# Expert rows gathered as separate U and V transfers, each into a ring of its own

### What does this kernel compute?

```python
def peer_mixer(h, w_q, keys_1, keys_2, u_tab, v_tab):
    ...
    experts = (e1 * PEER_N_KEYS + e2).reshape(t, PEER_HEADS * PEER_TOPK)      # t x 128
    gates = jax.nn.softmax(sc, axis=-1).reshape(t, PEER_HEADS * PEER_TOPK)
    nblk = t // PEER_TOKEN_BLOCK                                              # 4 blocks of 128

    def expert_block(args):
        hb, eb, gb = args
        a = jax.nn.gelu(jnp.einsum('td,ted->te', hb, u_tab[eb]).astype(jnp.float32), approximate=False)
        w = (gb * a).astype(hb.dtype)
        return jnp.einsum('te,ted->td', w, v_tab[eb])
    ...
x = x + gate2[:, None, :] * peer_mixer(h2, ...)
# then rms_norm, and a second block: two kinds of attention and a gated feed-forward layer
```

### What does the change do?

U and V rows are fetched from two tables by two indirect DMAs of 4 KB a partition. The U rows go into a ring of eight tiles and the V rows into one of ten, so the rings take 72 KB a partition together, as the nine joined slots did. GpSimd asks for the U rows of slot n and then for the V rows of slot n - 4. A U tile is free once its dot product is done; a V tile once its slot has been added, waited for in pairs. TensorE (and VectorE for its own slots) now waits for the V rows before it uses them. Two neighbouring V tiles share one semaphore. The joined table, made on the host outside the timed part, is gone.

```diff
-    G, DIAGS, HG = 2, 4, 4
+    G, DIAGS, HG, SKEW = 2, 4, 4, 4
...
-        self.ring = K.sb(ctx, "uv_ring", [P, RING, 2 * D])
+        self.u_rows = K.sb(ctx, "u_ring", [P, RU, D])
+        self.v_rows = K.sb(ctx, "v_ring", [P, RV, D])
...
-        self.s_land = [K.sem(f"rows_landed{r}") for r in range(RING)]
+        self.s_land = [K.sem(f"u_rows_landed{r}") for r in range(RU)]
+        self.s_vland = [K.sem(f"v_rows_landed{r}") for r in range(RV // 2)]
...
+    def v_landed(self, n):
+        return self.s_vland[n % self.RV // 2], 32 * (n // self.RV + 1)
...
     def pool(self, pool):
         K = self.K
-        for n in range(self.n):
+
+        def gather(n, rows, table, landed):
             b, s = divmod(n, SLOTS)
-            yield self.at(n - self.RING + 2.5)
-            if self.opens(b, s):
-                pool.wait_ge(self.s_idx, self.upto(b, s // TOPK))
-            if n >= self.RING:
-                pool.wait_ge(*self.added(n - self.RING))
             pool.indirect_dma_start(
-                out=self.ring[:, n % self.RING, :], out_offset=None, in_=K.uv,
+                out=rows, out_offset=None, in_=table,
                 in_offset=bass.IndirectOffsetOnAxis(ap=K.idx[self.blocks[b] % 2][:, s:s + 1], axis=0),
-            ).then_inc(self.s_land[n % self.RING], 16)
+            ).then_inc(landed, 16)
+        for n in range(self.n + self.SKEW):
+            b, s = divmod(n, SLOTS)
+            yield self.at(n - self.RU + 1.5)
+            if n < self.n:
+                if self.opens(b, s):
+                    pool.wait_ge(self.s_idx, self.upto(b, s // TOPK))
+                if n >= self.RU:
+                    pool.wait_ge(self.s_dot, n - self.RU + 1)
+                gather(n, self.u(n), K.u_table, self.s_land[n % self.RU])
+            if n >= self.SKEW:
+                m = n - self.SKEW
+                if m >= self.RV:
+                    pool.wait_ge(*self.added(m - m % 2 - self.RV + 1))
+                    if self.here(m - m % 2 - self.RV + 1):
+                        pool.wait_ge(*self.added(m - m % 2 - self.RV))
+                gather(m, self.v(m), K.v_table, self.s_vland[m % self.RV // 2])
...
             pe.wait_ge(self.s_diag, q + 1)
+            pe.wait_ge(*self.v_landed(n))
             for half in range(2):
                 ins = nc.tensor.matmul(self.bank(half), self.diag[q % self.DIAGS][:, :],
-                                       self.ring[:, n % self.RING, D + 512 * half:D + 512 * half + 512],
+                                       self.v(n)[:, 512 * half:512 * half + 512],
...
-        g = Gather(K, c1, list(range(TB)), x, 0.0, 2.6, (6, 7), 9, 4, 3)
+        g = Gather(K, c1, list(range(TB)), x, 0.0, 2.6, (6, 7), (8, 10), 4, 3)
```

More of the change, by code:

```diff
@@ L1057, in __init__ @@
         self.n = len(blocks) * SLOTS
-        HG, RING = self.HG, ring
-        self.RING, self.share, self.own, self.alone = ring, share, own, own * SLOTS
+        HG, (RU, RV) = self.HG, ring
+        self.RU, self.RV = ring
+        self.share, self.own, self.alone = share, own, own * SLOTS
         if share:
@@ L1094, in at, with u, v @@
         return self.start + self.us * n
+    def u(self, n):
+        return self.u_rows[:, n % self.RU, :]
+    def v(self, n):
+        return self.v_rows[:, n % self.RV, :]
+    def v_landed(self, n):
+        return self.s_vland[n % self.RV // 2], 32 * (n // self.RV + 1)
     def upto(self, r, h):
@@ L1248, in add @@
             b, s = divmod(n, SLOTS)
-            v, x = self.ring[:, n % self.RING, D:2 * D], self.w[:, s:s + 1]
+            v, x = self.v(n), self.w[:, s:s + 1]
             dve.wait_ge(self.s_w, n + 1)
+            dve.wait_ge(*self.v_landed(n))
             if s < self.share:
@@ L1300, in dve @@
                 dve.wait_ge(self.tails[b // 2].s_h, 4)
-            dve.wait_ge(self.s_land[n % self.RING], 16 * (n // self.RING + 1))
-            u = self.ring[:, n % self.RING, 0:D]
+            dve.wait_ge(self.s_land[n % self.RU], 16 * (n // self.RU + 1))
+            u = self.u(n)
             dve.tensor_tensor_reduce(u, u, self.h[b][:, :], 1.0, 0.0, ALU.mult, ALU.add,
@@ L2917, in build @@
         K.s_dram = nc.dram_tensor("s_dram", (TB, P, 2 * PEER_H, P), F32, kind="Internal").ap()
-        K.uv = I["peer_uv"]
+        K.u_table, K.v_table = I["peer_u"], I["peer_v"]
         K.b_dram = nc.dram_tensor("b_dram", (DIFF_H, P, 640), F32, kind="Internal").ap()
@@ L2962 @@
 _INS = ["x", "c_columns", "w_ada", "b_ada", "norm1_g", "norm2_g", "w_in_1", "w_gla_alpha", "b_gla_alpha", "gla_norm_g",
-        "swa_sinks", "swa_norm_g", "w_out_1", "w_peer_q", "peer_keys_1", "peer_keys_2", "peer_uv", "final_g",
+        "swa_sinks", "swa_norm_g", "w_out_1", "w_peer_q", "peer_keys_1", "peer_keys_2", "peer_u", "peer_v", "final_g",
         "norm1_w_2", "w_in_2", "q_norm_w_2", "k_norm_w_2", "lambda_q1_2", "lambda_k1_2", "lambda_q2_2",
@@ L2993 @@
     arrays, ins = {}, {}
-    inputs["peer_uv"] = _np.concatenate([inputs.pop("peer_u")[0], inputs.pop("peer_v")[0]], axis=1)
+    inputs["peer_u"], inputs["peer_v"] = inputs["peer_u"][0], inputs["peer_v"][0]
     gate, up = inputs.pop("w_gate_2")[0], inputs.pop("w_up_2")[0]
```

### What does the profiler show before the change?

One profiled execution on the slowest core, in us unless ns is written; L12 is line 12 of the kernel. 1 busy time (PEld: TensorE's weight loads), 2 busy tenths in 40 slices (PEclk: granted clock), 3 DMA queues, 4 the chain that ended last, 5 costly groups with the idle time before them and its releaser, 6 DMA issues. The chain is left out here.

```text
span 2375.5 us, 24800 instructions
## 1 busy us (share of the span) xinstructions
PE 2136.6 (90%) x8551; PEld 1391.5 (59%) x8551; DVE 1503.7 (63%) x2989; ACT 994.1 (42%) x2304; POOL 920.9 (39%) x680
## 2 busy tenths in 40 slices
PE   7999888999999777776999999889999988888999
PEld 4787676555554333332665444565666567657887
DVE  5758456789895676755678976766777654442111
ACT  3215534434333222232544578445343345445443
POOL 3532003343344433343333544333344315205887
PEclk9998899999999999999999999999999999999999
DMA  7720045999999999999999999999999953103554
GB/s 274 267 108 1 1 188 212 396 419 406 420 419 397 419 420 421 419 419 420 385 388 373 420 407 349 412 387 381 419 420 420 419 199 139 54 1 112 179 187 159
DMA packets 111080, 726.74 MB, mean 306 GB/s; under 512 B 12519, under 2 KB 13546, under 8 KB 29802
## 3 DMA queue, kind: packets, MB, share of 16 engines
q0 software_dynamic: 74800, 540.59, 55.7%
q1 hardware_dynamic: 35520, 184.43, 20.5%
q10 hardware_dynamic: 634, 0.14, 0.0%
HBM read 716.45 MB, written 8.66 MB: 305 GB/s over the span
## 5 line engine op out<-in xcount | busy, mean ns | idle before, releaser
L1386 PE MATMUL ps<-uv_ring_a,expert_diag_a 128*128 128x512 f32 x1920 | 892.2, 610 | 133.1 <-ACT expert_diag_a L1362 114.4
L1151 POOL DMA_INDIRECT uv_ring_a<-in_peer_uv_dram,expert_idx x512 | 586.3, 1145 | 927.5 <-PE ps L1386 891.7
L1303 DVE CUSTOM_DVE_ANT_0 uv_ring_a<-uv_ring_a,x_rows 128x1024 f32<-128x1024 f32 x512 | 619.9, 1219 | 151.5 <-DMA uv_ring_a<-in_peer_uv_dram,expert_idx 150.7
L1386 PEld LDWEIGHTS ps<-uv_ring_a,expert_diag_a 128*128 128x128 f32 x1920 | 359.8, 193 | 572.9 <-issue 359.3
L1347 ACT ACTIVATE expert_gelu_a<-expert_dot_a 128x2 f32<-128x2 f32 x256 | 52.1, 204 | 768.1 <-DVE expert_dot_a L1303 767.9
L1476 POOL TENSOR_TENSOR w_low_b<-w_raw,w_high_b 128x1024 fp32r<-128x1024 f32 x96 | 229.3, 2392 | 237.2 <-ACT w_high_b L1468 184.2
L1476 DVE TENSOR_TENSOR w_low_a<-w_raw,w_high_a 128x1024 fp32r<-128x1024 f32 x142 | 173.4, 1223 | 188.1 <-ACT w_high_a L1468 187.6
L1468 ACT CAST w_high_a<-w_raw 128x1024 fp32r<-128x1024 f32 x146 | 151.0, 1038 | 88.8 <-PE ps L1489 69.9
L1362 ACT ACTIVATE expert_diag_a<-ident,expert_weight_a 128x128 f32<-128x128 f32 x480 | 169.1, 395 | 1.5 <-PE ps L1386 0.9
L1468 ACT CAST w_high_b<-w_raw 128x1024 fp32r<-128x1024 f32 x98 | 102.8, 1052 | 109.1 <-PE ps L1489 77.8
L1353 ACT ACTIVATE expert_weight_a<-expert_gelu_a,expert_gate 128x1 f32<-128x1 f32 x512 | 122.9, 287 | 8.9
(11 more groups left out here) (469 smaller groups left out, 3469.9 us busy)
## 6 DMA issues: line engine op xcount, KB each, us to landing
w_raw<-in_w_gu_dram SPq DMA_DIRECT2D x44, 1024.0 KB, 7.2
w_raw<-in_w_in_dram SPq DMA_DIRECT2D x24, 1024.0 KB, 5.4
w_raw<-in_w_down_dram SPq DMA_DIRECT2D x22, 1024.0 KB, 6.9
w_raw<-in_w_out_dram SPq DMA_DIRECT2D x16, 1024.0 KB, 7.1
w_raw<-in_w_peer_q_dram SPq DMA_DIRECT2D x16, 1024.0 KB, 9.1
in_raw<-in_w_in_dram SPq DMA_DIRECT2D x20, 512.0 KB, 6.3
uv_ring_a<-in_peer_uv_dram,expert_idx POOLq DMA_INDIRECT x512, 13.5
swab<-in_w_ada_dram SPq DMA_DIRECT2D x13, 512.0 KB, 6.0
```

What stands on the lines that cost most here:

```text
L1151: pool.indirect_dma_start(out=self.ring[:, n % self.RING, :], out_offset=None, in_=K.uv, in_offset=bass.IndirectOffsetOnAxis(ap=K.idx[self ...
L1303: dve.tensor_tensor_reduce(u, u, self.h[b][:, :], 1.0, 0.0, ALU.mult, ALU.add, self.a[:, s:s + 1]).then_inc(self.s_dot, 1)
L1386: ins = nc.tensor.matmul(self.bank(half), self.diag[q % self.DIAGS][:, :], self.ring[:, n % self.RING, D + 512 * half:D + 512 * half + 512 ...
```

### How long did it take before?

| | before |
|---|---|
| time, median of 3 runs | 2381.02 us (2377.91 to 2381.82) |
| the profiled execution's own time | 2377.19 us |
| its span in the trace | 2375.5 us |
| TensorE busy | 2136.6 us (90%) |
| VectorE busy | 1503.7 us (63%) |
| ScalarE busy | 994.1 us (42%) |
| GpSimd busy | 920.9 us (39%) |
| DMA over the span | 726.74 MB, mean 306 GB/s |
| gather queue (software) | 74,800 packets, 540.59 MB |
| first and last gather issued | 394.0 us, 1899.6 us |
| last use of a V half on TensorE | 1924.7 us |

### What did the forecast say?

The prediction took the kernel to be bound by its transfers between about 500 and 1,870 us. It summed 2381 + 50 (smaller packets) - 15 (freed order) = 2416 us, with a range of 2352 to 2480 us.

### Faster or slower?

The kernel now needs 3.2% more time.

| | before | after |
|---|---|---|
| time, median of 4 runs | 2379.47 us | 2455.39 us (2451.89 to 2457.24) |
| ratio after to before | | 1.0323, 95% interval 1.0304 to 1.0343 |
| the profiled execution's own time and span | 2377.19, 2375.5 us | 2457.24, 2455.5 us |
| GpSimd busy | 920.9 us | 1522.9 us |
| last use of V rows on TensorE | 1924.7 us | 2004.1 us |

The account below looks back on a forecast made before the run.

Parts of the forecast that it names:

- the packets: Gather stage: halving each packet from 8 KB to 4 KB slows the transfers, estimated at +50 us.
- the freed order: Gather stage: dot products, not TensorE, release U slots, so more tiles are outstanding and fill 1 to 2% idle: -15 us.
- That the transfers bound the gather stage: Between about 500 and 1,870 us: DMA engines busy 98 to 101%, moving 394 to 415 GB/s; time per slot sets the end.
- The quarter: Gather stage: the share of the 210 us bound taken as the packet cost, +50 us.
- a bound of 210 us from the front stage: Gather stage at the front stage's 356 GB/s instead of 414: 0.41 us more per slot, 210 us for all slots.
- Twice as many gathers fit into GpSimd's time: GpSimd in the gather stage: 1,024 gathers at 1,145 ns take some 1,170 us of about 1,500, so they fit.

Follow-up runs that it names:

- the split alone: The kernel before, with two 4 KB gathers (U, then V) in place of one, into the same nine joined slots: 2425.05 us, ratio 1.0206.

### Why was the prediction right in its direction and wrong in its size?

The cause of the 76 us: 4 KB packets, fetched by twice as many gathers, cost 48 us when they were all that changed (2425.05 against 2377.43 us), and the delay of four slots, by which the V rows are asked for behind the U rows, costs 42 us (2455.39 us with it, 2413.53 us with that one number set to 0). The separate rings probably return about 12 us. 48 + 42 - 12 = 78 us; the three terms are the steps of one chain of kernels, so they add up by construction. The prediction had +50 for the packets and -15 for the freed order, 35 us together: the time measured lies in its range of 2352 to 2480 us, but the loss is twice the one it added up, because the delay had no term.

- **That the transfers bound the gather stage.** Right for the kernel before: filling GpSimd with work cost only 8 us. In the kernel after it holds between the ends of the blocks, not at them, where the transfers ran thin for want of requests. Nearly the whole loss lies in the stage: from the last use of V rows to the end it took 450.8 us before and 451.4 us after.
- **Smaller packets cost time, estimated at 50 us.** Right in kind, and near in size partly by luck. The quarter that was taken of a bound of 210 us from the front stage came from no row, and the 48 us that the split alone cost hold the time of twice as many gathers too, which the prediction put at nothing. In a stretch with full queues (880 to 960 us) the rate fell from 420 to 410 GB/s in the kernels with 4 KB packets and stayed at 420 where only GpSimd's work was added. As an estimate, 2.4% of a stage of about 1,500 us is 36 us. That the 356 GB/s of the front stage, with packets of 3.6 KB, was mostly something else than packet size is borne out by these 410 GB/s. The Trainium skill, DMA: Bandwidth & Descriptors, section Why small descriptors are slow (HBM only), has a fixed overhead of about three cycles per packet beside 32 bytes a cycle. By that page's figures, as an estimate, halving 8 KB packets costs about 1.2%; the trace shows the same direction and 2.4%, and the measurement decides.
- **Twice as many gathers fit into GpSimd's time.** They fit barely; the sum left a term out. The prediction counted 1,024 x 1.145 us = 1,170 us and left out the 0.30 us between two gathers; with it they take about 1,024 x 1.46 = 1,495 us of a stage of 1,611 us. Filling GpSimd with 1.02 us of idle work per slot in the kernel before cost 8 us, and with the split alone GpSimd had even less time over: it waited 91 us for free slots in 1,370 us, against 300 us with the filler. So no reserve was left: after a stall GpSimd catches up at one gather per 1.24 us at best, about the pace of the DMA engines.
- **The freed order only fills idle time and gains 15 us: this step failed, as the delay of the V rows had no term.** The prediction saw that U tiles come free earlier and that more tiles can be outstanding. It gave no price to what the delay of four slots does to the V rows; that missing term measured 42 us. They are requested behind a U gather that waits for a dot product, so the V rows of slot k are asked for only when the dot product of slot k - 4 is done, and they land 7.9 us after the request at the median. (TensorE may use the first of two neighbouring slots only when the V rows of both have landed, as they share a semaphore; this holds with the delay and without, and what it adds was not tried.) At the end of a block VectorE needs the finished sum before it can go on with dot products; so it waits for V rows that wait in GpSimd's order behind its own earlier dot products. It stood still 12.1 and 17.8 us at the first two ends of blocks, against 0 us on that wait without the delay (some 5 of these 30 us, as an estimate, are TensorE's lower clock after it had been idle), and GpSimd waited 84.7 us for dot products from 500 to 1,870 us, against 19.8 us. The part that the prediction did name, separate rings, is in line with its 15 us, as far as the 12 us are sure.
- **Where the wait sits.** ScalarE's wait for a free diagonal grew from 0.9 to 211 us, but with eight diagonals in place of four, where that wait is gone, the kernel took 2459.05 us. The wait was a symptom. TensorE's own waits before the products with V rows, for diagonals and rows together, are 145 us without the delay, 155 us with a delay of two slots and 178 us with four; the times are 2413.5, 2417.7 and 2455.4 us. With either delay TensorE mostly waits for rows and not for diagonals, so what counts is how much later it can go on: 10 us more in all with two slots, 34 us more with four. The Trainium skill, PSUM — Partial Sum Buffer, section Engine vs sequencer instructions, says that matmuls start and complete in program order; the trace agrees: after 4.02 us without V rows, four slots' products follow in one run of 9.76 us, and VectorE's update came only behind them.

How the 42 us divide between the ends of blocks and the attention and weight work of the second transformer block, which waits behind the same matmuls, was not separated by a run: neither moving the update to a later slot nor asking for the V rows ahead of the wait for a U tile was tried. The traces show that it is not one place. Against the kernel without the delay, which issued its first gather 3.9 us earlier, VectorE added the finished sum to the tokens 15.3, 25.3 and 34.2 us later at the ends of the first three blocks, and the last V rows were used 47.9 us later. Likewise the 48 us of the split divide only roughly, into about 36 us by the rate of the packets and some 8 us or more by GpSimd's time.

### What carries over to other kernels?

When a request is delayed to save buffers, price the wait of the last consumer in a block, not the average: an engine that executes in order turns one late tile into a stop for all that stands behind it, and if the next requests wait for that work, the transfers run thin too. A delay of two slots cost about 4 us here, which is within the noise, and one of four 42 us. Follow a new wait to what it holds before counting it: 211 us on ScalarE were worth nothing.

### What did the runs show of the hardware?

- An indirect gather of 128 rows takes GpSimd the same time for 4 KB rows as for 8 KB rows: 0.94 us at the median of either kernel, 1.16 us and 1.145 us in the mean, and 0.30 us between two of them. Single ones took up to 2.0 us (2.8 us at most); the slow ones of 1.9 to 2.0 us in the timelines ran while VectorE was busy, but others beside its dot products took 0.94 us, so what stretched them stays open.
- The DMA share stayed at 1.01 from 700 to 1,000 us while the rate fell from 415 to 395 GB/s. With packets of another size the same share means another rate.
- After 4.02 us of idle time TensorE's granted clock was 0.50 (1.2 GHz) for the next 5 us (799.2 to 804.2 us), having been 1.00 (2.4 GHz) from 786 to 795 us. So a wait for rows can cost more than its own length: after an idle time of 6.58 us eight products took 6.68 us, which took 3.67 us at the full clock.
